# A streaming encoder step on eight cores: ScalarE's order ahead of the last x tile, stream keys in two parts, channel sums on VectorE, the sigmoid in halves

## The chip, the cores and the metric

The kernel runs on the eight cores of one Trainium2 chip, the same program on each with other data. A core has TensorE (matrix products), VectorE, ScalarE and GpSimd, and SyncE, whose queue (SP) issues the transfers. The metric is the device time of the slowest core in microseconds (us). The engines run their own instruction lists and meet only at semaphores.

## The reference, cut to what matters

One layer of a hybrid encoder, on 1024 new frames of one prompt stream and 16 new frames of each of eight running streams with 1024 past frames:

```python
h = rmsnorm(x); proj = h @ w_in            # q k v iq ik iw glu gate_a gate_c
q, k, ik = rmsnorm per head of q, k, ik
score = sum over heads of relu(iq . ik) * iw       # frames not admissible: -1e30
sel = top_k(score, 256)
attn = softmax(q . k[sel] / 8 + rel_bias) @ v[sel]; attn_out = attn @ w_attn_out
u = glu_a * sigmoid(glu_b)
c = silu(layernorm(depthwise_conv31(u) + b)); conv_out = c @ w_conv_out
x = x + (sigmoid(gate_a) * attn_out + sigmoid(gate_c) * conv_out) @ w_out
x = x + swiglu(rmsnorm(x))
```

The layer norm of the conv runs over its 512 channels: with mean m over the channels, c - m is divided by the root of the mean of its square.

## The kernel before, in words

Each core takes 128 frames of the prompt (with the frames before them as keys) and one running stream, 144 own frames in all. Channels lie on the 128 partitions and frames along the columns, so a sum over channels is a product with a constant matrix. Weights come in tiles of 512 KB through a ring of slots; the SP queue loads a tile as soon as the product that used its slot has counted `job_done`.

`program()` writes out one list of steps, and every engine goes through that list (TensorE with two pairs of neighbours exchanged), each doing its part of a step. So the order of work is fixed by hand; an engine that waits holds up all that is behind it in its own list. Products go into four banks in turn (`job_banks`), three while units run; a product that reuses a bank waits for the reader of the product before it (`released`).

**Units.** Query, index key and key projections are 19 units: 4 of queries, 3 of index keys, 12 of keys (4 channel tiles by 3 groups of some 346 frames). For each unit TensorE makes the product (L603 for queries; L686 to L688 for the others, three matmuls for each of eight x tiles, with high and low parts of x and of the weights), ScalarE squares it (`squares`, L985), for keys GpSimd adds a small row (L1562), TensorE takes the mean over a head (`mean_square`, L703), ScalarE makes the inverse root by a logarithm and an exponential (`unit_root`, L1000 and L1001), and VectorE scales (`unit_done`, L1252 or L1257), which frees the bank. The high part of x tile k is made by ScalarE (`x_tile`, L966 and L967) when its transfer has landed, the low part by VectorE (`x_low`, L1211). Tile 7 is the last to come. The first index key unit, number 4, waits for the low parts one by one as it goes through the x tiles.

**Keys of the stream.** The scores of the running stream (1040 of them) become ordered integers on VectorE (`high_keys`, L1314 to L1320) in the step `heads_s`, between two units. ScalarE then searches the 256th largest key bit by bit (`stream_search`, L1046 to L1048), one bit behind each unit at first; VectorE searches the prompt's threshold itself (L1298).

**Attention and conv.** Then come the values, and nine tiles of attention (eight heads and the stream): logits on TensorE, bias and minimum on VectorE (L1404), exponentials on ScalarE (L1104), scaling on VectorE (L1432), transpositions on TensorE (L798) copied out by ScalarE and VectorE (L1121, L1468), products with the values (L813, L829). The 16 gate products (L603) stand among them; ScalarE copies each to `gates` (L1110). The 31 taps of the conv are spread over VectorE (L1188) and GpSimd (L1548, L1549), which keeps its product in `tap`. The norm is `conv_norm` on TensorE (L844), four matmuls over the four channel tiles, each of which the trace shows as two pieces; VectorE subtracts the mean (L1472), ScalarE squares (L1134), TensorE sums again, ScalarE takes the root (L1000, L1001), VectorE multiplies (L1477). Then one sigmoid runs over all 16 gates (L1139), eight silu over the conv, and attention outputs, conv outputs, the output projection and the feed-forward part follow as products one after the other (L603, L857, L870).

ScalarE holds the tables of a set of functions at a time; a change of the set is an instruction of its own in the trace, ACT_TABLE_LOAD, placed where the program asks for a set or ahead of a function that lacks it.

Of the kernel before, what the change touches and what calls it, by code (L numbers as in the profile page):

```python
# [24 lines left out]
I32 = mybir.dt.int32  # L25
# [103 lines left out]
def program():  # L129
# [23 lines left out]
    for i in range(ATT + 3):  # L153
        if i < ATT:
            s.append(("logits", i))
            if ORDER[i] == H:
                s.append(("logits_new", 0))
            s += [next(gates) for _ in range(2 if i < 5 else 1)]
        if 0 <= i - 2 < ATT:
            s.append(("turn", i - 2))  # L160
            if ORDER[i - 2] == H:
                s.append(("turn_new", 0))
        if i >= 3 and (i - 3 == ATT - 1 or consumer(i - 3) != consumer(i - 2)):
            s.append(consumer(i - 3))
        if i == POS[H] + 4:
            s.append(("stream_out", 0))
        if i == ATT:
            s.append(("conv_sum", 0))
        if i == ATT + 1:
            s += [("conv_var", 0), next(gates)]  # L170
# [126 lines left out]
def build(nc, A, O):  # L297
    with ExitStack() as ctx:
# [282 lines left out]
        def _(pe):  # L581
# [257 lines left out]
            def conv_norm(step, src, *needed):  # L839
                dst = begin((step, 0))[:, 0:EXT]  # L840
                for name, n in needed:
                    pe.wait_ge(S(name), n)
                for j in range(CT):
                    l = mm(dst, ones_c, src[:, j], start=j == 0, stop=j == CT - 1)  # L844
                l.then_inc(S("job_done"), 1)
# [27 lines left out]
            for step in PE_STEPS:  # L873
# [48 lines left out]
                elif kind == "conv_sum":  # L922
                    conv_norm("conv_sum", acc, ("conv_made", CT - CONV_DVE), ("conv_made_dve", CONV_DVE))
                elif kind == "conv_var":
                    conv_norm("conv_var", sqc, ("sqc_made", 1))
# [17 lines left out]
        def _(act):  # L943
# [83 lines left out]
            x_tile(7)  # L1027
            squares(2)
            unit_root(1)
            act.wait_ge(S("iq_made"), 3 * HP)  # L1030
# [3 lines left out]
            squares(3)  # L1034
            unit_root(2)
# [71 lines left out]
            for step in STEPS[STEPS.index(("gate", 0)):]:  # L1107
# [27 lines left out]
                elif kind == "conv_var":  # L1135
                    inverse_root(rsc, done(step)[:, 0:EXT]).then_inc(S("conv_rs"), 1)
                elif kind == "attn_out" and i == 0:
                    act.wait_ge(S("gate_made"), 2 * KD)
                    ac(gates, gates, ACT.Sigmoid).then_inc(S("gates_on"), 1)  # L1139
# [19 lines left out]
        def _(dve):  # L1159
# [40 lines left out]
            def x_low(k):  # L1200
# [12 lines left out]
                if k == KD - 1:  # L1213
                    unit_done(1)
                    add_squares()
                    unit_done(2)
# [70 lines left out]
            convolve(4)  # L1287
            near_table()
# [21 lines left out]
            def high_keys():  # L1310

                dve.wait_ge(S("heads_done"), 1)
                ints, tmp = score_s.bitcast(I32), key_high.bitcast(I32)
# [3 lines left out]
                ch.link(ve.tensor_scalar(tmp, ints, 31, 0x7fffffff, ALU.arith_shift_right, ALU.bitwise_and))  # L1317
                ch.link(ve.tensor_tensor(ints, ints, tmp, ALU.bitwise_xor))
# [29 lines left out]
            bits, searching = iter(range(31, -1, -1)), False  # L1348
            next_split = 1
            for kind, i in STEPS:  # L1350
# [14 lines left out]
                elif kind == "heads_s":  # L1365
                    high_keys()
                elif kind == "ms" and i >= U_IK - 1:
                    unit_done(i)
                    if U_IK <= i < U_K:
                        split_index_keys(i - U_IK)  # L1370
# [69 lines left out]

            def stream_values_made():

                v = vn[0:QS, KD]
                dve.wait_ge(S("v_s_high"), 2)
                ch.link(ve.tensor_tensor(v, v_s_low[0:QS], v, ALU.add))
                ve.tensor_scalar(v, v, vscale[0:QS, KD:KD + 1], None, ALU.mult).then_inc(S("v_s_made"), 1)

            for step in STEPS:
# [13 lines left out]
                elif kind == "turn":  # L1462
# [5 lines left out]
                    ve.tensor_copy(pt[i % 4][:, 4:8], bank(7).rearrange("p (k q) -> p k q", k=4)).then_inc(S("pt_high"), 1)  # L1468
                elif kind == "conv_sum":
# [13 lines left out]
                elif kind == "conv_out":  # L1483
                    src = done(step)
                    if i >= 2:
# [192 lines left out]
```

## Time and profile before

| | before |
|---|---|
| time, median of 3 runs | 425.19 us (425.16 to 425.73) |
| profiled execution, its time and its span | 425.79 us, 424.0 us |
| spans of the eight cores | 418.8 to 424.0 us |
| TensorE busy | 413.0 us, 97% |
| VectorE, ScalarE, GpSimd busy | 231.4 us, 181.0 us, 96.9 us |
| chain that ended last, by engine | TensorE 83%, DMA 8%, VectorE 5%, ScalarE 2% |

The span is the time from the first to the last instruction of the slowest core, here core 2. In the rows PE is TensorE, DVE is VectorE, ACT is ScalarE, POOL is GpSimd. A row of a timeline has the start, the time, the engine, the line of the kernel, the operation, what it writes and reads with its shapes, how many such instructions it merges, and in brackets the idle time of the engine before it and who ended that.

### The profile page before, as it was taken

The page shows a single profiled execution, that of the slowest core. Times are in us where ns is not written, and L with a number is a line of the kernel's source. Part 1 is how long each engine was busy: PE and PEld are TensorE (multiplying, and loading weights), DVE is VectorE, ACT ScalarE, POOL GpSimd, SP SyncE. Part 2 cuts the span into 40 slices and gives each one's busy share as a digit, 9 for nine tenths or more (in the row PEclk, how much of TensorE's full clock was granted, in tenths as well). Part 3 has the DMA queues.
Part 4 walks back from the last instruction along what each step waited for, and adds up shares of the span by engine and source line. Part 5 has one row for each costly group of instructions (what it writes and reads, how often), then busy time and mean ns, then how long its engine had stood idle before and what let it go on. Part 6 is the DMA issues. An engine that isn't in the chain of part 4 may idle for free.

```text
span 424.0 us, 7453 instructions; the slowest of 8 cores (418.8 to 424.0 us)
## 1 busy us (share of the span) xinstructions
PE 413.0 (97%) x2927; PEld 381.0 (90%) x2927; DVE 231.4 (55%) x510; ACT 181.0 (43%) x356; POOL 96.9 (23%) x164
## 2 busy tenths in 40 slices
PE   7999899999999999999999999999999999999997
PEld 7999889988889888878886779999999999999997
DVE  0576766895799799998789761434222222220000
ACT  2645654574269699799942357313000000000000
POOL 1010002132379888877214000000000000000000
PEclk9999988999999999999999999999999999999999
DMA  7999934410301200109998923788887878876882
GB/s 178 318 312 327 318 128 148 150 49 2 99 3 49 101 0 0 51 0 276 325 366 249 230 81 99 231 261 279 267 257 271 279 261 270 268 241 200 264 272 66
DMA packets 28489, 79.98 MB, mean 189 GB/s; under 512 B 4400, under 2 KB 10648, under 8 KB 28200
## 3 DMA queue, kind: packets, MB, share of 16 engines
q1 hardware_dynamic: 28456, 79.52, 59.0%
q8 instruction: 23, 0.38, 0.4%
q14 instruction: 10, 0.08, 0.1%
HBM read 76.59 MB, written 2.91 MB: 188 GB/s over the span
## 4 chain that ended last, share of the span: by engine, by line
PE 83%; DMA 8%; DVE 5%; ACT 2%; issue 1%; SPq 0%; DVEq 0%
PE ps L857 20%; PE ps L603 16%; PE ps L870 10%; DMA buf<-in_x 5%; PE ps L686 4%; PE ps L687 4%; PE ps L688 4%; PE ps L752 4%; PE ps L751 3%; PE ps L753 3%; PE ps L778 3%; DMA buf<-in_w_main 3%; PE ps L703 2%; PE ps L722 2%; PE ps L798 1%
## 5 line engine op out<-in xcount | busy, mean ns | idle before, releaser
L603 PEld LDWEIGHTS ps<-buf,buf 128*128 128x128 f32 x768 | 99.1, 189 | 6.3 <-issue 5.5
L603 PE MATMUL ps<-buf,buf 128*128 128x144 f32 (+1 forms) x768 | 101.0, 290 | 1.1 <-DVE buf L1482 0.6
L857 PE MATMUL ps<-buf,buf 128*128 128x144 f32 x704 | 86.6, 286 | 0.0
L857 PEld LDWEIGHTS ps<-buf,buf 128*128 128x128 f32 x704 | 86.4, 190 | 0.0
L1298 DVE TENSOR_SCALAR_CACHE_REDUCE buf<-buf,buf 128x1024 uint8<-128x1024 f32 (+1 forms) x34 | 43.4, 1277 | 0.9
L870 PE MATMUL ps<-buf,buf 128*128 128x144 f32 x352 | 43.3, 286 | 0.0
L870 PEld LDWEIGHTS ps<-buf,buf 128*128 128x128 f32 x352 | 43.2, 190 | 0.0
L686 PE MATMUL ps<-buf,buf 128*128 128x346 f32 (+1 forms) x120 | 42.4, 354 | 0.6 <-DVE buf L1257 0.6
L1046 ACT ACTIVATE buf<-buf,buf 128x1040 uint8<-128x1040 f32 x32 | 37.0, 1156 | 6.5 <-DVE buf L1320 3.4
L687 PE MATMUL ps<-buf,buf 128*128 128x346 f32 (+1 forms) x120 | 39.7, 331 | 0.0
L688 PE MATMUL ps<-buf,buf 128*128 128x346 f32 (+1 forms) x120 | 39.5, 329 | 0.0
L1155 ACT ACTIVATE buf<-buf 128x144 f32<-128x144 f32 x22 | 7.1, 323 | 73.9 <-DVE buf L1509 73.8
L1549 POOL TENSOR_TENSOR buf<-buf,buf 128x174 f32<-128x174 f32 x60 | 34.2, 570 | 5.0
L1548 POOL TENSOR_SCALAR buf<-buf,buf 128x174 f32<-128x174 f32 x60 | 33.9, 564 | 4.4
L1512 DVE TENSOR_TENSOR buf<-ps,buf 128x144 f32<-128x144 f32 x22 | 6.8, 307 | 35.5 <-PE ps L857 35.5
L686 PEld LDWEIGHTS ps<-buf,buf 128*128 128x128 f32 x120 | 23.7, 197 | 2.3 <-issue 1.4
L751 PE MATMUL ps<-buf,buf 128*128 128x512 f32 x64 | 25.6, 400 | 0.0
L752 PE MATMUL ps<-buf,buf 128*128 128x512 f32 x64 | 25.4, 397 | 0.0
L1562 POOL TENSOR_TENSOR buf<-buf,buf 128x346 f32<-128x346 f32 (+1 forms) x15 | 16.3, 1088 | 38.9 <-ACT buf L985 38.7
L753 PE MATMUL ps<-buf,buf 128*128 128x512 f32 x64 | 25.1, 392 | 0.0
L687 PEld LDWEIGHTS ps<-buf,buf 128*128 128x128 f32 x120 | 23.6, 197 | 1.2 <-issue 0.2
L1518 DVE TENSOR_TENSOR buf<-ps,buf 128x144 f32<-128x144 f32 x8 | 2.5, 308 | 40.3 <-PE ps L870 40.3
(172 smaller groups left out, 560.6 us busy)
## 6 DMA issues: line engine op xcount, KB each, us to landing
buf<-in_w_main SPq DMA_DIRECT2D x92, 512.0 KB, 5.3
buf<-in_w_down SPq DMA_DIRECT2D x16, 512.0 KB, 6.0
buf<-in_w_kv SPq DMA_DIRECT2D x9, 512.0 KB, 11.4
buf<-in_x SPq DMA_DIRECT2D x8, 433.0 KB, 11.2
buf<-in_w_down SPq DMA_DIRECT2D x8, 384.0 KB, 4.4
buf<-in_cache_k SPq DMA_DIRECT2D x1, 2048.0 KB, 16.2
buf<-in_cache_v SPq DMA_DIRECT2D x1, 2048.0 KB, 20.1
bias_scr<-buf SPq DMA_DIRECT2D x1, 1536.0 KB, 6.4
```

Of the source, the lines that this page charges most:

```text
L603: l = mm(dst, w[:, k0 + k], v, start=k == 0, stop=k == len(src) - 1)
L686: mm(dst, hi[:, k], hhi[:, k, r], start=k == 0, stop=False)
L687: mm(dst, hi[:, k], hlo[:, k, r], start=False, stop=False)
L688: l = mm(dst, lo[:, k], hhi[:, k, r], start=False, stop=k == KD - 1)
L751: mm(dst, hhi[:, k, r], kvhi[:, s, k], start=k == 0, stop=False)
L752: mm(dst, hhi[:, k, r], kvlo[:, s, k], start=False, stop=False)
L753: l = mm(dst, hlo[:, k, r], kvhi[:, s, k], start=False, stop=k == KD - 1)
L857: l = mm(dst, tile(step)[:, k], h2[:, k], start=k == 0, stop=k == KD - 1)
L870: l = mm(dst, tile(step, i)[:, k - k0], hid[:, k], start=k == 0, stop=k == FT - 1)
L1046: ch.link(ac(hit_stream, keys, ACT.Sign, bias=half_thr, accum_out=half_sum))
L1298: ch.link(ve.tensor_scalar(hit, sc, t, None, op, ALU.add, accum_out=n))
L1549: l = gp.tensor_tensor(acc[:, j], tap, acc[:, j], ALU.add)
```

## The change

Four edits. First, on ScalarE the squares of unit 2 and the root of unit 1 go ahead of x tile 7, and the root of unit 2 and the squares of unit 3 ahead of the copies of the index queries; on VectorE the scaling of unit 1 goes ahead of the bias table and of x tile 7. Second, `high_keys` is cut: `signs` (copy and sign mask) stays in the step `heads_s`, and the other three passes come behind the scaling of the next unit. Third, VectorE adds the four channel tiles of the conv, and later those of its squares, into `tap` by a `tensor_reduce`, in the steps that copy out transpositions 6 and 8; each norm product is then one matmul in place of four. The last gate product goes ahead of the second norm product. Fourth, ScalarE loads the sigmoid's tables right behind the conv norm's root, and the sigmoid runs in two halves; the attention outputs wait for the first, the conv outputs for the second.

```diff
--- before.py
+++ after.py
@@ -167,7 +167,7 @@
         if i == ATT:
             s.append(("conv_sum", 0))
         if i == ATT + 1:
-            s += [("conv_var", 0), next(gates)]
+            s += [next(gates), ("conv_var", 0)]
     s += [("attn_out", ct) for ct in range(KD)] + [("conv_out", ct) for ct in range(KD)]
     s += [("out", ct) for ct in range(KD)] + [("ms2", 0)]
     for f in range(FT):
@@ -840,9 +840,7 @@
                 dst = begin((step, 0))[:, 0:EXT]
                 for name, n in needed:
                     pe.wait_ge(S(name), n)
-                for j in range(CT):
-                    l = mm(dst, ones_c, src[:, j], start=j == 0, stop=j == CT - 1)
-                l.then_inc(S("job_done"), 1)
+                mm(dst, ones_c, src).then_inc(S("job_done"), 1)
 
             def second_norm():
 
@@ -920,9 +918,9 @@
                 elif kind == "stream_out":
                     turn_stream()
                 elif kind == "conv_sum":
-                    conv_norm("conv_sum", acc, ("conv_made", CT - CONV_DVE), ("conv_made_dve", CONV_DVE))
+                    conv_norm("conv_sum", tap, ("conv_added", 1))
                 elif kind == "conv_var":
-                    conv_norm("conv_var", sqc, ("sqc_made", 1))
+                    conv_norm("conv_var", tap, ("conv_added", 2))
                 elif kind == "conv_out":
                     product(step, [ct_[:, j] for j in range(CT)], k0=CT * (i % 2), ready=None if i else "c_made", each=2)
                 elif kind == "attn_out":
@@ -1024,15 +1022,15 @@
             squares(0)
             squares(1)
             unit_root(0)
-            x_tile(7)
             squares(2)
             unit_root(1)
+            x_tile(7)
+            unit_root(2)
+            squares(3)
             act.wait_ge(S("iq_made"), 3 * HP)
             for e in range(2):
                 for to in (e, 1 - e):
                     ac(iq_high[half(to), :, e], iq[half(e)], ACT.Copy).then_inc(S("iq_split"), 1)
-            squares(3)
-            unit_root(2)
 
             half_bits = iter([(part_, bit) for part_ in range(2) for bit in range(HALF - 1, -1, -1)])
 
@@ -1134,9 +1132,12 @@
                     ac(sqc, acc, ACT.Square).then_inc(S("sqc_made"), 1)
                 elif kind == "conv_var":
                     inverse_root(rsc, done(step)[:, 0:EXT]).then_inc(S("conv_rs"), 1)
+                    act.preload_act_table_set("sigmoid_and_others")
                 elif kind == "attn_out" and i == 0:
                     act.wait_ge(S("gate_made"), 2 * KD)
-                    ac(gates, gates, ACT.Sigmoid).then_inc(S("gates_on"), 1)
+                    for e in range(2):
+                        g = slice(KD * e, KD * e + KD)
+                        ac(gates[:, g], gates[:, g], ACT.Sigmoid).then_inc(S("gates_on"), 1)
                     act.wait_ge(S("conv_normed"), 1)
                     for j in range(CT):
                         for a, b in ((slice(0, P), slice(0, P)), (slice(P, OWN), slice(EXT - QS, EXT))):
@@ -1211,7 +1212,6 @@
                 ve.scalar_tensor_tensor(hlo[:, k], x[:, k], col("g_mix", k), hhi[:, k].bitcast(F32), ALU.mult, ALU.subtract)\
                     .then_inc(S("h_split"), 1)
                 if k == KD - 1:
-                    unit_done(1)
                     add_squares()
                     unit_done(2)
 
@@ -1285,6 +1285,7 @@
             split_low(0)
             unit_done(0)
             convolve(4)
+            unit_done(1)
             near_table()
             x_low(7)
 
@@ -1307,14 +1308,18 @@
                 else:
                     ch.link(ve.tensor_tensor(thr[:, 0:1], thr[:, 0:1], flip, ALU.bitwise_xor))
 
-            def high_keys():
+            ints, tmp = score_s.bitcast(I32), key_high.bitcast(I32)
+
+            def signs():
 
                 dve.wait_ge(S("heads_done"), 1)
-                ints, tmp = score_s.bitcast(I32), key_high.bitcast(I32)
                 v = ve.tensor_scalar(score_s, bank(4, w=3, n=QS), 0.0, None, ALU.add)
                 v.then_inc(S("score_s_made"), 1)
                 dve.wait_ge(S("score_s_made"), 1)
                 ch.link(ve.tensor_scalar(tmp, ints, 31, 0x7fffffff, ALU.arith_shift_right, ALU.bitwise_and))
+
+            def high_keys():
+
                 ch.link(ve.tensor_tensor(ints, ints, tmp, ALU.bitwise_xor))
                 ch.link(ve.tensor_scalar(tmp, ints, HALF, None, ALU.arith_shift_right))
                 ve.tensor_copy(key_high, tmp).then_inc(S("high_key_made"), 1)
@@ -1345,7 +1350,7 @@
                     l = ve.tensor_scalar(sc, sc, NEG, None, ALU.mult)
                 l.then_inc(S("mask_made"), 1)
 
-            bits, searching = iter(range(31, -1, -1)), False
+            bits, searching, keys_open = iter(range(31, -1, -1)), False, False
             next_split = 1
             for kind, i in STEPS:
                 if kind == "norm":
@@ -1363,9 +1368,13 @@
                         .then_inc(S("iw_made"), 1)
                     split_index_queries()
                 elif kind == "heads_s":
-                    high_keys()
+                    signs()
+                    keys_open = True
                 elif kind == "ms" and i >= U_IK - 1:
                     unit_done(i)
+                    if keys_open:
+                        high_keys()
+                        keys_open = False
                     if U_IK <= i < U_K:
                         split_index_keys(i - U_IK)
                     splitting = next_split < 2 or next_split < 6 and i >= U_IK or i >= U_K + 6 and next_split < NKV
@@ -1438,6 +1447,10 @@
                     dve.wait_ge(S("sq2_summed"), k - 1)
                 ve.tensor_tensor(sq2[:, 0], sq2[:, 0], sq2[:, k], ALU.add).then_inc(S("sq2_summed"), 1)
 
+            def add_channels(tiles):
+
+                ve.tensor_reduce(tap, tiles.rearrange("p j t -> p t j"), AX.X, ALU.add).then_inc(S("conv_added"), 1)
+
             def stream_values_made():
 
                 v = vn[0:QS, KD]
@@ -1466,6 +1479,13 @@
                     if i >= 4:
                         dve.wait_ge(S("job_done"), JOB[consumer(i - 4)] + 1)
                     ve.tensor_copy(pt[i % 4][:, 4:8], bank(7).rearrange("p (k q) -> p k q", k=4)).then_inc(S("pt_high"), 1)
+                    if i == ATT - 3:
+                        dve.wait_ge(S("conv_made"), CT - CONV_DVE)
+                        dve.wait_ge(S("conv_made_dve"), CONV_DVE)
+                        add_channels(acc)
+                    if i == ATT - 1:
+                        dve.wait_ge(S("sqc_made"), 1)
+                        add_channels(sqc)
                 elif kind == "conv_sum":
                     src = done(step)
                     ch.wait()
@@ -1482,6 +1502,8 @@
                     ve.tensor_tensor(merged[:, i], src[:, 0:OWN], gates[:, i], ALU.mult).then_inc(S("attn_gated"), 1)
                 elif kind == "conv_out":
                     src = done(step)
+                    if i == 0:
+                        dve.wait_ge(S("gates_on"), 2)
                     if i >= 2:
                         dve.wait_ge(S("merged"), i - 1)
                     ve.tensor_tensor(part[i % 2], src[:, 0:OWN], gates[:, KD + i], ALU.mult).then_inc(S("conv_gated"), 1)
```

## Rows read from the trace of the kernel before

**Rows 1.** The page's busy time: us, share of the span, instructions.

```profile
PE 413.0 (97%) x2927; PEld 381.0 (90%) x2927; DVE 231.4 (55%) x510; ACT 181.0 (43%) x356; POOL 96.9 (23%) x164
```

**Rows 2.** The list of cores: span and mean granted TensorE clock.

```profile
core 2: 424.0 us, clock 0.992
core 3: 418.8 us, clock 1.000
core 7: 420.0 us, clock 0.996
```

**Rows 3.** Timeline of TensorE, core 2, 53 to 66 us.

```profile
53.80 0.62 PE L703 MATMUL ps<-buf,buf 128*128 128x144 f32 x2 [1.99 <-ACT buf L1001]
...
57.12 0.49 PE L687 MATMUL ps<-buf,buf 128*128 128x348 f32 x1
...
57.77 0.32 PE L687 MATMUL ps<-buf,buf 128*128 128x348 f32 x1
...
65.57 0.49 PE L687 MATMUL ps<-buf,buf 128*128 128x346 f32 x1
```

**Rows 4.** Timeline of TensorE, core 3, the same product.

```profile
51.80 0.51 PE L703 MATMUL ps<-buf,buf 128*128 128x144 f32 x2 [1.51 <-ACT buf L1001]
```

**Rows 5.** Timeline of TensorE, core 7, the same product.

```profile
52.98 0.41 PE L703 MATMUL ps<-buf,buf 128*128 128x144 f32 x2
```

**Rows 6.** Timeline of core 2, 117 to 127 us, all engines.

```profile
117.88 0.49 ACT L1001 ACTIVATE buf<-buf 128x346 f32<-128x346 f32 x1
118.05 1.86 DVE L1318 TENSOR_TENSOR buf<-buf,buf 128x1040 int32<-128x1040 int32 x1
121.64 0.57 DVE L1257 SCALAR_TENSOR_TENSOR buf<-ps,buf,buf 128x346 f32<-128x346 f32 x1
122.35 0.40 PE L686 MATMUL ps<-buf,buf 128*128 128x346 f32 x1 [0.60 <-DVE buf L1257]
123.70 0.46 ACT L985 ACTIVATE buf<-ps 128x346 f32<-128x346 f32 x1
124.24 0.93 POOL L1562 TENSOR_TENSOR buf<-buf,buf 128x346 f32<-128x346 f32 x1 [1.59 <-ACT buf L985]
126.24 0.74 PE L703 MATMUL ps<-buf,buf 128*128 128x346 f32 x2
```

**Rows 7.** Timeline of TensorE, core 2, 251 to 292 us.

```profile
251.05 1.45 PE L844 MATMUL ps<-buf,buf 128*128 128x174 f32 x8
252.34 1.03 PE L798 MATMUL ps<-buf,buf 128*128 128x128 f32 x8
...
254.38 1.42 PE L844 MATMUL ps<-buf,buf 128*128 128x174 f32 x8 [0.90 <-ACT buf L1134]
...
257.69 1.97 PE L813 MATMUL ps<-buf,buf 128*64 128x128 f32 x32
259.58 4.19 PE L603 MATMUL ps<-buf,buf 128*128 128x144 f32 x32
264.32 27.68 PE L603 MATMUL ps<-buf,buf 128*128 128x144 f32 x224 [0.55 <-DVE buf L1482]
```

**Rows 8.** Timeline of ScalarE and VectorE, core 2: x tile 7.

```profile
50.82 1.07 ACT L966 ACTIVATE buf<-buf 128x1040 f32<-128x1040 f32 x1 [2.68 <-DMA buf<-in_x]
...
52.98 1.30 DVE L1211 SCALAR_TENSOR_TENSOR buf<-buf,buf,buf 128x1040 fp32r<-128x1040 f32 x1 [2.22 <-ACT buf L967]
```

**Rows 9.** Timeline of VectorE, core 2: the mean taken off.

```profile
252.54 0.88 DVE L1472 TENSOR_TENSOR buf<-buf,ps 128x696 f32<-128x696 f32 x1 [2.92 <-PE ps L844]
```

**Rows 10.** Timeline of ScalarE, core 2, 255 to 264 us.

```profile
255.84 0.41 ACT L1000 ACTIVATE buf<-ps,buf 128x174 f32<-128x174 f32 x1 [0.77 <-PE ps L844]
256.26 1.28 ACT L1001 ACT_TABLE_LOAD   x1
257.55 0.35 ACT L1001 ACTIVATE buf<-buf 128x174 f32<-128x174 f32 x1
...
261.29 2.12 ACT L1139 ACTIVATE buf<-buf 128x2304 f32<-128x2304 f32 x1
```

## The prediction, made before the changed kernel was run

> **What bounds the kernel now.** I read the busy shares first: TensorE is busy 97% of the span [rows 1], so time can only come from its few waits and from its clock. Then the list of cores, because the slowest core makes the time: core 2 ends at 424.0 us, core 3 at 418.8 and core 7 at 420.0 [rows 2]. The five microseconds between them are what to explain. For that I took TensorE's waits core by core and then its timeline around each wait. Four waits recur: before the mean square of query unit 2 (L703, 1.99 us on core 2, 1.51 on core 3, none on core 7) [rows 3 to 5], before the unit product at 122.35 (0.60) [rows 6], before the second product of the conv norm (0.90), and before the fifth attention output (0.55) [rows 7]. The reader is to see in those rows the bracket: idle time and who ended it.
>
> The list of cores is explained by the first wait. From the start of that L703 to the end of the span core 3 takes 418.8 - 51.80 = 367.0 us, core 7 takes 420.0 - 52.98 = 367.0, and core 2 takes 424.0 - 53.80 = 370.2 [rows 2 to 5]. So the rest of the kernel is the same on all, and core 2 loses 3.2 us more. The rows say where: right after its 1.99 us of idleness its matmuls last 0.49 us instead of the 0.32 that the same 348 columns take later, and once more at 65.57 [rows 3]; that is the clock at 1.2 GHz in place of 2.4. Core 3, idle for 1.51 us at the same place, keeps its full clock (mean 1.000) [rows 2, 4]. The sum is made against the profiled execution, 425.79 us, of which 424.0 is span and 1.8 lies around it; it stands 0.6 above the median of the runs.
>
> **Part 1: squares and a root ahead of x tile 7.** ScalarE's queue had the tile of the last frames, which waits for its DMA (Square at 50.82 after 2.68 us idle [rows 8]), ahead of the squares of unit 2 and root 1. TensorE's L703 needs both. Now they come first. Unit 3 ends where the wait began: 53.80 - 1.99 = 51.81 on core 2, 50.29 on core 3 [rows 3, 4]. Squares 2 and root 1 need only products that ended some 2 us before, so L703 starts with no wait. What is late next is the x tile itself: product 4 takes x tile by x tile, eight groups of three matmuls, and its eighth group needs the low part of tile 7. That part starts on VectorE at 52.98 and takes 1.30 us, so it ends at 54.28 [rows 8]. TensorE gets to the eighth group at 51.81 + 0.3 for L703 + 21 matmuls at 0.16 us (half of the 0.32 shown, which overlap by two; an estimate) = 55.4: 1.1 us of room. Behind the x tile on ScalarE now stand root 2, squares 3 and the four copies of the index queries; all three end, by the lengths they had, within 0.5 us of where they did, and the norm products that want them are seven instructions further on TensorE. On VectorE the scaling of unit 1 is moved ahead of the bias table and of tile 7, into time in which VectorE waited 2.22 us for that tile [rows 8], so it costs nothing; if the tile lands early, it costs at most its four instructions, about 1 us, of the same room. No DMA is moved, nor anything of GpSimd's or SP's queue.
>
> The wait goes on each core: 1.99 on core 2, 1.51 on core 3, nothing on core 7. With it goes what I take to be the cause of core 2's first half-clock stretch. Core 7 is the late one in what is left: it comes to L703 at 52.98, and no other core came there later once its wait is taken off. On core 7 the tile had landed early, so ScalarE now does it about 2.3 us later than before; the low part then ends near 55.5 (3.46 us from Square to low part, as on core 2 [rows 8], from a root that ends about 52.0) against 52.98 + 0.3 + 3.4 = 56.6. No wait, room 1.1. Price of part 1 on the slowest core: from core 2's 424.0 to core 7's 420.0, so 4.0 us. Bounds: 2.0 (the wait alone, the clock loss of 3.2 stays and core 2 ends at 422.0) to 4.0, since core 7 caps it.
>
> **Part 2: stream keys in two parts.** VectorE ran five passes over 1040 keys and only then the scaling (L1257 at 121.64) that frees the bank for the product at 122.35 [rows 6]. Now two passes run, then the scaling, then the other three. Root 12 ends at 117.88 + 0.49 = 118.37 [rows 6], so the scaling starts near 118.5 and is over by 119.1: the 0.60 is gone. But the three passes start at about 119.0 instead of 118.05, so the high keys come 0.9 us later. ScalarE's first search step waits for them, and squares 14 stand behind that step: 123.70 becomes 124.6. GpSimd then adds the epsilon row (124.24, 0.93 us), now to 126.1, and the mean square product, at 126.24 before [rows 6], would be free to start at 126.24 - 0.60 = 125.64. It must wait until about 126.15. So the wait of 0.60 comes back as one of 0.5; I book 0.1. Bounds: 0 to 0.6, the second if the passes get shorter without the scaling between.
>
> **Part 3: the end of attention.** Times on core 2 as before. The sum product took 251.05 to 252.34 for eight pieces [rows 7], 0.16 each; one product over channels already added is two pieces, 0.32. The same for the square product: 0.97 saved twice. The channel sums cost VectorE two tensor_reduce of 4 x 174 columns. No row has that operation. The nearest is the subtraction over the same 696 columns, 0.88 us [rows 9]; per column an integer pass of 1040 in 1.86 us [rows 6] gives 1.24, a plain pass at half the 0.88 gives 0.44. I take 0.88. The first stands ahead of the scaling of the last probabilities and of a copy, both wanted by the transposition that starts at 251.37 now: over 2 us of room. The second waits for ScalarE's squares. From the subtraction's start to the square product went 1.84 us (252.54 to 254.38 [rows 7, 9]); the subtraction now starts at 251.57, so squares are there at 253.4 and the sum at 254.3. TensorE meanwhile transposes (252.34 to the wait's begin at 253.48, so 1.14 us, to 252.5) and runs the last gate product, moved ahead now; with the square product it took 257.69 - 254.38 = 3.31 us, so 2.02 alone, to 254.5 [rows 7]. So the square product doesn't wait: 0.90 gone, room 0.2.
>
> Next late is ScalarE. The logarithm starts 0.5 us after the square product, 255.1; logarithm, table load and exponential went 255.84 to 257.90, 2.06 us [rows 10], so 257.1. Now a table load for the sigmoid stands there, 1.28 us, to 258.4, and behind it the copy of the last attention heads, which was free before; with at most 0.35 for the copy it is done at 258.8. TensorE ends the heads' product at 254.5 + 0.32 + 1.89 (257.69 to 259.58 [rows 7]) = 256.7 and does three quarters of the first attention output, 0.74 us, then waits from 257.5 to 258.8: a new wait of 1.3. The sigmoid's first half (half of 2.12 us [rows 10], at most 1.3) ends by 260.1, and the fifth output, at 264.32 before, needs it only at 258.8 + 26 pieces at 0.124 = 262.0. So the 0.55 is gone, and the fifth output is 2.3 us earlier. The second half, another table load and eight silu end by 265.5; the conv outputs start at 262.0 + 3.9. VectorE's new wait for the second half has only the merges behind it, later still. Bounds of part 3: 1.0 (the passes at 1.24 and a load twice as dear) to 2.8.
>
> Of ScalarE's load the row shows 1.28 us and the next function 0.01 us after it [rows 10]. The Trainium skill, page "ScalarE: Activation LUTs", section "What ACT_TABLE_LOAD costs", adds a drain of about 1.38 us to each load, 2.66 in all. The row shows no such gap, so the trace doesn't agree; by the page part 3 would give 0.9 and the time would be 420.8.
>
> **Sum.** Core 7: 420.0 - 0.1 - 2.3 = 417.6; core 2: 424.0 - 1.99 - 0.1 - 2.3 less 1.6 to 3.2 of clock = 416.4 to 418.0. With 1.8 around the span: 419.4 us. I don't take off the 0.6 to the median, since the slowest core will be another.
>
> **Rivals.** (a) A half-clock stretch stays. For it: core 2's second one at 65.57 has no wait ahead of it [rows 3]. Against: no other core shows one there. One such stretch costs 1.6, half of 3.2: 419.4 + 1.4 = 420.8, two 422.4. (b) The load holds ScalarE longer than its row, and the new wait eats most of part 3: 420.8, and with slow channel sums up to 421.5. For it: the copy of the heads now stands behind a load on the path; against: the row's 1.28. (c) The change doesn't do what it says: the x tile was late for another reason, TensorE waits for it in product 4 instead, and core 2 keeps wait and clock loss; with part 3 alone 423.4, with neither 425. Against: the room of 1.1 us on both cores. (d) Slower: the channel sums, read across four distant blocks, are much dearer. Each microsecond beyond 1.2 delays the square product, each beyond 2.2 the last transposition; with 6.4 us gained elsewhere, from 4.9 us each it decides, and at 6 us the time is 428. Against: the rows give 0.44 to 1.24.
>
> **Chances.** Forecast 0.55; (a) 0.19, (b) 0.11, (c) 0.10 (half of it within 0.2% of 425.19, about what a measurement can tell from no change), (d) 0.05. Faster 0.89, the same 0.06, slower 0.05. The forecast's own range is 418.2 to 420.3; to hold eight in ten it must take in (a) with one stretch and most of (b): 417.9 to 421.9.
>
> **What would show it.** L703 on every core without a wait and no 0.49 us matmuls behind it; core 7, or whichever core ends unit 3 last, slowest; no wait at 122, but one of half a microsecond before L703 near 126; two pieces in each norm product; a wait of about 1.2 us on the copy of the last heads inside the first attention output. A tensor_reduce over 2 us, a wait in the middle of product 4, or a core still losing 3 us after it would make the forecast wrong.

## The result, and the profile after

The changed kernel takes 420.42 us (median of five; four of them lie between 419.72 and 421.46, with a median of 420.32); the kernel before took 425.6 in the same comparison. Runs in which the cores of a die showed a clock of 0.82 to 0.93, one of these five and one or two of some experiments, are left out of every other number here. The ratio is 0.987, interval 0.985 to 0.990: faster by 5.2 us, or 1.3%. The forecast of 419.4 is one microsecond too low. The time lies inside the range of 417.9 to 421.9, just outside the 418.2 to 420.3 that the forecast by itself was given, and 0.4 us from the 420.8 of rival (a). The profiled execution took 420.21 us, its span is 418.4 on core 5. Where it is not said otherwise, that execution stands for the changed kernel, and a segment "from A to B" is the difference of two starts on TensorE.

The busy times and the list of cores, the latter with span and mean granted TensorE clock, answer [rows 1, 2]:

```profile
PE 409.6 (98%) x2915; PEld 377.6 (90%) x2915; DVE 233.8 (56%) x512; ACT 180.9 (43%) x357; POOL 96.1 (23%) x164
```

```profile
core 0: 418.1 us, clock 0.996
core 1: 416.9 us, clock 1.000
core 2: 417.9 us, clock 1.000
...
core 5: 418.4 us, clock 0.996
core 6: 418.2 us, clock 0.996
```

The spread of the cores has gone from 5.2 us to 1.5. The three slowest are the three at 0.996, and that is the first thing to see: the slowest core still loses clock. TensorE's timeline on core 5 shows where:

```profile
52.24 0.41 PE L703 MATMUL ps<-buf,buf 128*128 128x144 f32 x2
...
58.99 1.98 PE L649 MATMUL ps<-buf,buf 128*128 128x1 f32 x18
60.89 1.37 PE L643 MATMUL ps<-buf,buf 128*128 128x346 f32 x2
61.56 1.00 PE L686 MATMUL ps<-buf,buf 128*128 128x346 f32 x1
62.35 0.49 PE L687 MATMUL ps<-buf,buf 128*128 128x346 f32 x1
...
64.60 0.32 PE L686 MATMUL ps<-buf,buf 128*128 128x346 f32 x1
```

L703 has no bracket: the wait of [rows 3, 4] is gone here, and it is on all eight cores. But behind two microseconds of one-column products (L649, the norm of the frames) matmuls take 0.49 us instead of 0.32, without any idle time ahead of them. The view by stretches of the same core names it (time, busy time and count of PE, PEld, DVE, ACT, POOL, then the granted clock, the DMA share and GB/s):

```profile
60.00:62.00 2.00, 2.00 (x13) 1.55 (x12) 1.97 (x6) 0.00 (x0) 0.00 (x0) 0.77 0.04 16
62.00:64.00 2.00, 2.00 (x8) 1.94 (x7) 1.74 (x6) 0.82 (x4) 1.05 (x4) 0.50 0.00 0
64.00:66.00 2.00, 2.00 (x12) 2.00 (x12) 1.57 (x2) 0.36 (x1) 1.05 (x1) 0.88 0.74 270
```

The granted clock is 0.50, that is 1.2 GHz, while PE is busy throughout. From L703 to the end core 5 takes 418.4 - 52.24 = 366.2 us; cores without such a stretch take 364.6 to 364.9, as core 2 (53.12 to 417.9: 364.8). It stands where the stretch of 65.57 in [rows 3] stood, and it costs 1.2 to 1.5 us.

The x tile's part of ScalarE and VectorE, core 2, answers [rows 8]: squares 2 (51.12) and root 1 now precede the tile (52.39), and its low part on VectorE ends the three rows.

```profile
51.12 0.29 ACT L983 ACTIVATE buf<-ps 128x144 f32<-128x144 f32 x1 [2.06 <-PE ps L603]
...
52.39 1.07 ACT L964 ACTIVATE buf<-buf 128x1040 f32<-128x1040 f32 x1 [0.30 <-DMA buf<-in_x]
...
54.55 1.30 DVE L1212 SCALAR_TENSOR_TENSOR buf<-buf,buf,buf 128x1040 fp32r<-128x1040 f32 x1 [1.08 <-ACT buf L965]
```

The low part ends at 55.85; the eighth group of unit 4 begins at 56.71. TensorE does not wait, with 0.9 us to spare.

The stream keys, core 2, all engines, answer [rows 6]:

```profile
115.23 1.31 DVE L1323 TENSOR_TENSOR buf<-buf,buf 128x1040 int32<-128x1040 int32 x1
...
117.58 0.59 PE L686 MATMUL ps<-buf,buf 128*128 128x346 f32 x1
...
118.39 1.16 ACT L1044 ACTIVATE buf<-buf,buf 128x1040 uint8<-128x1040 f32 x1 [3.76 <-DVE buf L1325]
...
120.87 0.93 POOL L1584 TENSOR_TENSOR buf<-buf,buf 128x346 f32<-128x346 f32 x1 [2.10 <-ACT buf L983]
...
121.95 0.82 PE L703 MATMUL ps<-buf,buf 128*128 128x346 f32 x2 [0.16 <-POOL buf L1584]
```

The unit product has no wait, and the wait that comes back before the mean square behind it is 0.16 us. From the mean square of unit 12 to that of unit 15 the changed kernel takes 13.62 us, the one before 14.02.

The end of attention on TensorE, core 2, answers [rows 7]:

```profile
246.91 0.56 PE L843 MATMUL ps<-buf,buf 128*128 128x174 f32 x2
247.31 1.04 PE L798 MATMUL ps<-buf,buf 128*128 128x128 f32 x8
...
250.75 0.53 PE L843 MATMUL ps<-buf,buf 128*128 128x174 f32 x2 [0.33 <-DVE buf L1452]
251.21 1.97 PE L813 MATMUL ps<-buf,buf 128*64 128x128 f32 x32
253.11 1.00 PE L603 MATMUL ps<-buf,buf 128*128 128x144 f32 x6
255.03 30.89 PE L603 MATMUL ps<-buf,buf 128*128 128x144 f32 x250 [0.92 <-ACT buf L1123]
```

and the same end on VectorE and ScalarE, with [rows 9, 10] as their counterparts:

```profile
247.51 0.88 DVE L1492 TENSOR_TENSOR buf<-buf,ps 128x696 f32<-128x696 f32 x1 [1.24 <-PE ps L843]
...
249.24 1.36 DVE L1452 TENSOR_REDUCE buf<-buf 128x174 f32<-128x696 f32 x1 [0.17 <-ACT buf L1132]
...
251.74 1.28 ACT L999 ACT_TABLE_LOAD   x1
253.03 0.35 ACT L999 ACTIVATE buf<-buf 128x174 f32<-128x174 f32 x1
...
253.40 1.28 ACT L1135 ACT_TABLE_LOAD   x1
...
254.70 0.28 ACT L1123 ACTIVATE buf<-ps 128x128 f32<-128x128 f32 x1
```

The second channel sum holds the square product for 0.33 us, and TensorE stops inside the first attention output until ScalarE, behind the early table load, copies the last heads. From the sum product to the feed-forward part the kernel before takes 40.79 us on each core, the changed one 38.83.

### The profile page after: what moved, and what is told of

It is laid out like the page before. It is cut to its first block, busy times and chain, and to the rows that moved or that the text cites. A ratio compares the mean times of both kernels' runs of the same rounds, so it can differ in the third digit from the quotient of the medians.

```text
span 418.4 us, 7435 instructions; the slowest of 8 cores (416.9 to 418.4 us)
## 1 busy us (share of the span) xinstructions
PE 409.6 (98%) x2915; PEld 377.6 (90%) x2915; DVE 233.8 (56%) x512; ACT 180.9 (43%) x357; POOL 96.1 (23%) x164
## 4 chain that ended last, share of the span: by engine, by line
PE 83%; DMA 6%; DVE 4%; ACT 3%; SPq 2%; issue 1%; POOL 0%; DVEq 0%
PE ps L855 21%; PE ps L603 16%; PE ps L868 10%; PE ps L686 4%; PE ps L687 4%; PE ps L688 4%; PE ps L752 4%; PE ps L753 4%; PE ps L751 4%; DMA buf<-in_w_main 3%; PE ps L778 3%; DMA buf<-in_x 3%; PE ps L703 2%; PE ps L722 2%; PE ps L798 1%
## 5 line engine op out<-in xcount | busy, mean ns | idle before, releaser
L686 PE MATMUL ps<-buf,buf 128*128 128x346 f32 (+1 forms) x120 | 41.7, 347 | 0.0
L687 PE MATMUL ps<-buf,buf 128*128 128x346 f32 (+1 forms) x120 | 39.0, 325 | 0.0
L688 PE MATMUL ps<-buf,buf 128*128 128x346 f32 (+1 forms) x120 | 39.0, 325 | 0.0
L1570 POOL TENSOR_SCALAR buf<-buf,buf 128x174 f32<-128x174 f32 x60 | 32.5, 542 | 4.4
```

The source lines that it names most:

```text
L686: mm(dst, hi[:, k], hhi[:, k, r], start=k == 0, stop=False)
L687: mm(dst, hi[:, k], hlo[:, k, r], start=False, stop=False)
L688: l = mm(dst, lo[:, k], hhi[:, k, r], start=False, stop=k == KD - 1)
```

## The experiments

Each edit is made to the changed kernel; the code is cut to the lines that matter. Medians are set beside the changed kernel's 420.32, or 419.54 where it ran again on the same chip. The four runs from the channel sum's place to the doubled one-column products come from a chip on which the kernel before took 426.8, so there the rows count and not the medians.

**Part 1 undone** on ScalarE; VectorE keeps its new order.

```diff
-            squares(2); unit_root(1); x_tile(7); unit_root(2); squares(3); (copies)
+            x_tile(7); squares(2); unit_root(1); (copies); squares(3); unit_root(2)
```

> The changed kernel with its first part undone: x tile 7 again ahead of squares 2 and root 1. Theory (the early wait and the half clock behind it are worth about 3.3 us on the slowest core, the rest of the change 2.2): the wait before L703 is back, 1.3 to 2.1 us on the cores whose last x tile lands late, a core that waits about 2 us or more runs half-clock matmuls (0.49 us) behind it, and the time is about 423.3 us (422.3 to 424.3), ratio to before about 0.995. From L703 to the end 364.8 us on cores at full clock. Rival (the half clock only moves from here to the norm products, so nothing but the wait is gained): 421.5 us. Rival (the part is worth nothing, the late tile is waited for anyway): 420.4 us.

Measured: 422.1 us (421.16 to 422.59). The waits are back on all cores, 0.68 to 2.35 us. Only the longest is followed by the half clock, on core 0; core 6, with 1.81, keeps its clock there. TensorE on core 0:

```profile
53.25 0.51 PE L703 MATMUL ps<-buf,buf 128*128 128x144 f32 x2 [2.35 <-ACT buf L999]
...
54.94 0.49 PE L688 MATMUL ps<-buf,buf 128*128 128x348 f32 x1
```

Three other cores have a stretch behind the norm products. So part 1 is worth 1.8 us of the median and not 3.3: the theory fell, the rival (421.5) came nearer.

**Part 3 undone** (four matmuls for each norm product and no sums on VectorE, the gate product behind the second, one sigmoid, no early load).

```diff
-                mm(dst, ones_c, src).then_inc(S("job_done"), 1)
+                for j in range(CT):
+                    l = mm(dst, ones_c, src[:, j], start=j == 0, stop=j == CT - 1)
```

> The changed kernel with the end of attention as before: four matmuls in each norm product, the gate product behind the second, one sigmoid, no early table load. Theory (the end of attention is worth 1.94 us): from L703 to the end of the span 364.8 + 1.9 = 366.7 us on cores at full clock, the waits of 0.90 and 0.55 are back, time about 422.3 us. Rival (the products downstream gave part of it back or the gain is from elsewhere): 365.5 us or less, time 421.2 or less.

Measured: 421.13 us (421.03 to 421.66). Sum product to feed-forward part 40.44 us, 1.61 more than changed, but not 40.79; from L703 to the end most cores at full clock take 366.2, between the theory's 366.7 and the rival's 365.5, and the time is the rival's. TensorE, core 2:

```profile
247.65 1.42 PE L844 MATMUL ps<-buf,buf 128*128 128x174 f32 x8 [0.90 <-ACT buf L1134]
...
257.24 6.00 PE L603 MATMUL ps<-buf,buf 128*128 128x144 f32 x47 [0.20 <-DVE buf L1494]
```

The 0.90 is back, the 0.55 is 0.20. The 0.35 us lie between the sigmoid and VectorE's first scaling of an attention output, which frees the bank: here the sigmoid ends at 256.68 and VectorE starts at 256.79, in the kernel before at 263.41 and 263.87, and so on all eight cores. Why VectorE started 0.35 us later there stays open.

**Part 2 undone** (five passes in one piece).

```diff
                     signs()
-                    keys_open = True
+                    high_keys()
```

> The changed kernel with the five passes over the stream keys again in one go. Theory (cutting them is worth 0.4 us): the wait of 0.60 before the unit product is back, no wait before the mean square one unit later, from the mean square of unit 12 to that of unit 15 14.0 us in place of 13.6, from L703 to the end 365.2, time about 420.8. Rival (my forecast's 0.1): 364.9 and 420.5.

Measured: 421.08 us (419.96 to 421.62); units 12 to 15 take 13.98 to 14.04 us, and the wait is back:

```profile
117.09 0.39 PE L686 MATMUL ps<-buf,buf 128*128 128x346 f32 x1 [0.59 <-DVE buf L1257]
```

Part 2 is worth 0.4 us on the path, as the theory had it, and the first of the three passes takes 1.86 us again instead of 1.31.

**No early table load.**

```diff
-                    act.preload_act_table_set("sigmoid_and_others")
```

> The changed kernel without the sigmoid's table load behind the conv norm's root; the load then comes by itself ahead of the sigmoid, behind the copy of the last heads. Theory (the load on that place holds the copy and makes the 0.92 us wait inside the first attention output): that wait is gone, the first half of the sigmoid still ends before the fifth attention output, from L703 to the end 363.9 us, time about 419.5. Rival (the load moves the sigmoid onto the path): a wait before the fifth output instead, 364.4 to 364.8 us, time 420.0 to 420.4.

Measured: 418.69 us (417.93 to 419.12), ratio to before 0.985 (0.982 to 0.987). Sum product to feed-forward part 37.65, so 1.18 less. ScalarE and TensorE, core 2:

```profile
252.02 0.35 ACT L999 ACTIVATE buf<-buf 128x174 f32<-128x174 f32 x1
252.09 11.17 PE L603 MATMUL ps<-buf,buf 128*128 128x144 f32 x89
252.27 0.26 ACT L1123 ACTIVATE buf<-ps 128x128 f32<-128x128 f32 x1
...
252.55 1.28 ACT L1139 ACT_TABLE_LOAD   x1
```

The copy goes ahead of the load, TensorE runs 89 pieces without a stop, and the first half of the sigmoid is still in time. The early load was a loss of 1.18 us on the path, more than the bracket of 0.92 in the theory; the median fell by 1.6, of which the path does not explain the rest.

**Where the channel sum's time is.** The reduction reads neighbouring columns, so what it sums is not what the norm needs:

```diff
-                ... tiles.rearrange("p j t -> p t j") ...
+                ... tiles.rearrange("p j t -> p (j t)").rearrange("p (t j) -> p t j", j=CT) ...
```

> The changed kernel, but the two channel sums add four neighbouring columns in place of four columns 174 apart (so the conv norm's sums are of the wrong columns); the count of elements is the same. Theory (tensor_reduce costs 1.35 us for 696 columns however they lie): 1.35 again, the wait of 0.33 before the square product stays. Rival (the distance of the four blocks makes it slow): about 0.88, as the subtraction of 696 columns, and no wait.

Measured: 421.38 us in one execution, in which one core came to L703 at 55.46, three microseconds late, after a stretch at a low clock between 8 and 20 us. The sum itself, VectorE, core 2:

```profile
248.73 0.88 DVE L1452 TENSOR_REDUCE buf<-buf 128x174 f32<-128x696 f32 x1 [0.16 <-ACT buf L1132]
```

0.88 in place of 1.36: with columns that lie together the operation takes what I had booked, and the square product does not wait. The other 0.48 us is the distance of 174 columns between the terms. The theory fell.

**Two additions for the second sum.**

```diff
-                        add_channels(sqc)
+                        ch.link(ve.tensor_tensor(sqc[:, 0:2], sqc[:, 0:2], sqc[:, 2:4], ALU.add))
+                        ve.tensor_tensor(tap, sqc[:, 0], sqc[:, 1], ALU.add).then_inc(S("conv_added"), 1)
```

> The changed kernel, but the second channel sum, that of the squares, is two tensor_tensor adds (348 and 174 columns) in place of the tensor_reduce. Theory (the tensor_reduce, mis-sized by 0.47 us, is what the square product waits for): the adds take about 0.9 us together, the wait of 0.33 is gone; as ScalarE's load then still stands ahead of the copy, the root, load and copy come 0.4 us earlier too and the fifth output with them: from the sum product to the feed-forward part 38.4 us in place of 38.84, time about 420.0. Rival (something else sets the square product, or two instructions with a wait between are as slow): 38.8 and 420.4.

Measured: 419.47 and 421.01 us. VectorE, core 2:

```profile
249.43 0.52 DVE L1488 TENSOR_TENSOR buf<-buf 128x348 f32<-128x348 f32 x1 [0.17 <-ACT buf L1132]
...
249.98 0.34 DVE L1489 TENSOR_TENSOR buf<-buf 128x174 f32<-128x174 f32 x1
```

0.89 us from start to end of both, the wait of 0.33 gone, sum product to feed-forward part 38.38: 0.45 gained.

**The one-column products in threes** among the matmuls of unit 5 (the added lines):

```diff
+                    if u == U_IK + 1 and 2 <= k < 5:
+                        for t in range(3 * k - 6, 3 * k - 3):
+                            token_norm(t)
```

> The changed kernel, but the nine products with one column (L649, 18 pieces, 2 us together) stand in threes among the wide matmuls of unit 5 in place of between the norm products. Theory (the stretch of one-column products is what lets the clock fall behind it, on one to three cores an execution, 1.3 to 1.5 us each): no core shows 0.49 us matmuls near 62 us, all cores need 364.8 us from L703 to the end, time about 419.2. Rival (the clock falls there at random, whatever stands there): two or three cores of eight still do, time about 420.4.

Measured: 422.97 us (from 422.44). From L703 to the end cores at full clock take 365.2 to 365.7, against 364.6 to 364.9 in the changed kernel. TensorE, core 7:

```profile
61.77 0.83 PE L648 MATMUL ps<-buf,buf 128*128 128x1 f32 x6 [0.42 <-DVE buf L1365]
...
64.19 0.99 PE L648 MATMUL ps<-buf,buf 128*128 128x1 f32 x6
...
65.56 0.49 PE L688 MATMUL ps<-buf,buf 128*128 128x346 f32 x1
```

Spread, they now wait for VectorE's small row, and the half clock comes all the same, on cores 5 and 7. The theory missed, two cores of eight are what the rival had. But the edit brought a new wait along, so by itself it settles nothing.

**The one-column products twice.**

```diff
-                for t in range(KD + 1):
+                for t in 2 * list(range(KD + 1)):
```

> The changed kernel with the nine one-column products done twice, 2 us more of them on every core. Theory (these products let the clock fall): six or more of the eight cores show matmuls of 0.49 us behind them, and stay at half clock no shorter than before. Rival (at random): two or three cores, as in the changed kernel. Either way all cores are 2 us later behind it.

Measured: 425.95 us in one execution. All eight cores have the half clock behind them, as the theory had it; TensorE, core 4:

```profile
57.99 3.98 PE L649 MATMUL ps<-buf,buf 128*128 128x1 f32 x36
...
63.06 0.49 PE L687 MATMUL ps<-buf,buf 128*128 128x346 f32 x1
```

**One product of nine columns in their place.**

```diff
-                for t in range(KD + 1):
-                    n = min(P, T - t * P)
-                    mm(dst[0:n, VS + t:VS + t + 1], ssum[:, t * P:t * P + n], ones_d[:, 0:1])
+                mm(dst[:, VS:VS + KD + 1], ones_d, ssum[:, 0:KD + 1])
```

> The nine one-column products of the frame norm (L649) are replaced by a single product of nine columns; it sums the first nine frames for all, so the norms of the frames are not those of the reference. Theory, that these products let the clock fall: behind the norm no core shows 0.49 us matmuls, the stretch from the mean square of query unit 2 to the end is 364.7 - 1.8 = 362.9 us on every core, cores with a mean clock below 1.000 get rarer than the quarter of the changed kernel's, and the time falls by more than the 1.8 us of the products, to some 417 us. Rival, that the clock falls there because of the small products ahead of them or the end of the queries: one to three of eight cores still carry a stretch of 1.5 us, and the time falls by 1.8 us alone, to some 418.2 us.

Measured: 419.01 us (418.51 to 419.98). The theory held for the clock: no core of the profiled execution has a half-clock stretch, and of 32 core executions one has a mean clock below 1.000, against 21 of 80 of the changed kernel. The count carries this and not the one profile: with the nine products in place there are profiled executions with no stretch too, those of the next two edits. The theory's time was wrong, and so was the rival's. TensorE, core 2:

```profile
57.99 0.28 PE L647 MATMUL ps<-buf,buf 128*128 128x9 f32 x2
...
63.90 0.82 PE L701 MATMUL ps<-buf,buf 128*128 128x348 f32 x2 [1.14 <-POOL buf L1582]
```

Most of what is saved comes back as a wait for GpSimd's small row, so the rest is 364.4 to 364.7 us: the nine products cost 0.3 us of path at most, and the clock.

**The two best edits together, and the measure beside them** (no early load and two additions; no early load alone; the changed kernel again).

> The early table load is left out and the second channel sum is two additions instead of a reduction. Theory: the two gains lie behind one another on TensorE's path and add up: 38.83 us from the sum product to the feed-forward part, less 1.19 (the load), less 0.45 (the additions), gives 37.2 us; from the mean square of query unit 2 to the end 362.9 to 363.0 us on a core with a full clock, the time 2.1 to 2.2 us below the changed kernel's, some 418.2 us. Rival: without the load ahead of it the copy of the last heads is early anyway, and the square product's wait hides behind it or the sigmoid's first half becomes late for the fifth output; then the distance stays at 37.6 and the time at that of the kernel without the load.

> The changed kernel without the early table load, once more, on the chip of the kernel with both edits. Theory: 37.65 us from the sum product to the feed-forward part and 1.7 us less than the changed kernel. Rival: the gain on the path is 1.2 us and the other 0.5 came from a chip on which the half-clock stretch was rarer; then it is 1.2 us less than the changed kernel.

> The changed kernel itself, once more, as the measure for the other two on this chip. Theory: 420.4 us, with one to three cores that show one half-clock stretch behind the norm products and the slowest core among them. Rival: the stretch falls on other cores from execution to execution, so that the slowest core has none in this one; then its span is near 417.5 us.

Measured: 418.18 (417.24 to 419.96), 418.91 (417.66 to 421.0) and 419.54 us (419.25 to 421.5), with the kernel before at 424.6. Sum product to feed-forward part 37.20, 37.65 and 38.83: on the path the two gains add up as expected. TensorE, core 2, of both edits together:

```profile
248.64 0.53 PE L843 MATMUL ps<-buf,buf 128*128 128x174 f32 x2
...
251.00 5.17 PE L603 MATMUL ps<-buf,buf 128*128 128x144 f32 x40
```

The square product and the attention outputs have no bracket any more. The medians differ by 1.4 and 0.6 us, less than the 2.1 and 1.7 expected and than the 1.63 and 1.18 of the path. Which core is slowest, and with how many stretches, changes from execution to execution: a single profile of the changed kernel gave cores 0, 5 and 6 a stretch behind the norm, this one cores 1 and 2, of which core 2 is the slowest of all, as the theory had it. The version with both edits has a ratio to before of 0.985 (0.982 to 0.988), the changed kernel on the same chip 0.988 (0.986 to 0.991); it has the lower median, though the intervals overlap.

## Why the prediction was right, and where it was wrong

Cores with a full clock give an account without the clock. In the comparison that the kernel with both edits ran in, such cores had a mean span of 420.14 us before and 416.33 changed, 3.8 less. The parts give 1.45 for part 1 (cores reach L703 at 53.21 on average with part 1 undone, at 51.76 in the other three kernels run beside it; the eight waits in the kernel before average 1.44), 0.40 for part 2 and 1.95 for part 3, 3.80 in all. That this meets the 3.8 so closely is partly luck: the changed kernel's own mean start of L703 was 52.34 in one execution and 51.29 in another, and part 3, undone, gave 1.61. The slowest core gained 4.8 (423.07 to 418.25 on average), more than the full-clock cores did, and stretches at a low clock became rarer.

**Part 1.** Right: no wait before L703, none in unit 4, and the list of cores became narrow. The step that failed is the clock of the slowest core, and with it the sign that the core that ends unit 3 last would be slowest: core 2 ends it last, at 53.12, and core 5 with its stretch is slowest. I priced part 1 at 4.0 us by letting core 2 lose both its half-clock stretches, though for the second, with no wait ahead of it [rows 3], I had no cause. Rival (a), a stretch that stays, is what the profiled execution shows, and its place is the one that rival named; by the counts below it should have been the likeliest. It priced a stretch at 1.6 us but added 1.4 in its sum; 1.2 to 1.5 were measured. The list [rows 2] gives a maximum over eight cores, and that keeps a stretch if any core has one. Over the comparisons 43% of the core executions of the kernel before (109 of 256) and 44% with part 1 undone (14 of 32) have a mean clock below 1.000, 26% of the changed kernel's (21 of 80); the slowest core is one of them in 8 of its 10 executions. Part 1 makes the stretches rarer, it does not end them. The mean clock counts more than the two stretches of [rows 3], though: core 7 of the kernel before, at 0.996 in [rows 2], has neither. It loses its clock far earlier, behind a wait of 1.98 us at the first norm (L632), where nothing was changed:

```profile
10.00:12.00 2.00, 2.00 (x8) 2.00 (x8) 0.00 (x0) 0.12 (x1) 0.00 (x0) 0.50 1.02 268
```

The prediction took core 7's late start of L703 as a cap; the start differs from execution to execution, and the changed kernel's slowest core came there 0.7 us earlier.

**Part 2.** Booked 0.1, measured 0.40. The wait came back where I said, but as 0.16 instead of 0.5. The term that was off is the first of the moved passes, taken at its old 1.86 us; moved, it takes 1.31, and undone 1.86 again. That a pass could get shorter without the scaling was only in the bounds. GpSimd's rows on core 2, of the kernel before and of the changed one, show what differs:

```profile
117.34 1.46 POOL L1562 TENSOR_TENSOR buf<-buf,buf 128x348 f32<-128x348 f32 x1 [3.34 <-ACT buf L985]
```

```profile
115.04 0.42 POOL L1570 TENSOR_SCALAR buf<-buf,buf 128x174 f32<-128x174 f32 x1
```

When the pass starts, a GpSimd instruction is under way: it has 0.75 us to go in the kernel before (118.05 to 118.80) and 0.23 in the changed one (115.23 to 115.46). In both the pass ends 1.1 us after that instruction, on all eight cores, and with part 2 undone as well. That the pass waits for GpSimd there fits these rows; no run moved GpSimd's instruction by itself.

**Part 3.** Predicted 2.3, measured 1.95. Up to the heads' product I had 2.9 us of gain, and the starts show 6.64 (251.05 to 257.69 [rows 7]) against 4.30 (246.91 to 251.21), so 2.34. Two terms were mis-sized. The reduction takes 1.36 us in place of 0.88, outside my upper bound of 1.24, so the square product waits 0.33 where I had 0.2 of room. And a norm product of two pieces takes 0.40 and 0.46 from start to start, in place of 0.32. The new wait behind the early load came where I put it: 255.03 - 253.11 - 0.74 = 1.18 us against 1.3. The wait that it replaced was worth more than its bracket of 0.55: between the starts at 259.58 and 264.32 lie 32 pieces of 0.1225, so 0.82 us was lost there. Hence only 0.39 was given back in the outputs, not 0.6.

Rival (b) did not come: the loads last 1.28 us, each starts 0.01 to 0.02 us after the function ahead of it, and the next function 0.01 to 0.02 us after the load, here as in [rows 10]. The drain that the Trainium skill adds on the page "ScalarE: Activation LUTs", section "What ACT_TABLE_LOAD costs", does not show in these rows; the measurement decides. But even at 1.28 us the early load was on the path, and the prediction priced it without asking what the sum would be if the load stood behind the copy. Rival (c) fell with the missing wait, rival (d) with 1.36 us.

**The sum.** Predicted for the slowest core 417.6, measured 418.4. The slowest core begins L703 at 52.24 instead of core 7's 52.98 (-0.7), has one stretch (+1.4), and the parts behind miss by +0.35 and -0.3: +0.75 together. Misses of both signs cancelled in part, so that the sum came within one microsecond was partly luck.

## What to carry to other kernels

When the time is that of the slowest of many cores, a loss that hits one core in four is likely to be in it (here in 8 of 10 executions): take it as the likely case, and look at mean spans of cores without it to see what an edit is worth. Before a table load is moved ahead to hide it, list what stands behind it on ScalarE: one copy that TensorE needs makes the load a wait. Price a wait from start to start, not by its bracket, and a reduction by how far apart its terms lie.

## What the runs showed of the hardware

The granted clock fell to half with TensorE busy all the time, behind 2 us of one-column matmuls: on three of eight cores in one execution of the changed kernel and two in another, on none to three in the versions that leave these products alone, on eight of eight behind 4 us of them, and on none where one product stood in their place. After idle time, of the waits before L703 in the two kernels that have them, the three longest (1.99, 2.07 and 2.35 us) were followed by it, those up to 1.81 us never. Why one core falls and another with the same rows does not stays open. A sum of four terms over 174 columns on VectorE took 1.36 us with the terms 174 columns apart and 0.88 with the terms side by side. An integer pass over 1040 columns on VectorE took 1.86 us in one place and 1.31 in another; in both it ended 1.1 us after the GpSimd instruction that was under way when it began.
